# Narrow chunks woven between wide ones, eight gate blocks as steps of the first head segments, early loads for the first head

## The edit

- The blocks are listed anew: index blocks stand between the k and v blocks, and the eight gate blocks of the delta heads (`late_gate`) leave the projection.
- The pieces of the projection are now chunks: behind each wide chunk come narrow chunks of the blocks beside it, with the two narrow blocks of the last two wide blocks at the end. VectorE empties the narrow banks in place of ScalarE. The index units go 4 to each of 12 wide pieces in place of 6 to each of 8, and the selection steps stand at chosen pieces.
- The eight gate blocks run as 32 steps `G_chunk` and 8 steps `G_out` of the first two head segments, out of `own`, which is now kept past the projection; `Z_silu` does their SiLU.
- The head's convolved rows (`yk`, `yv`, `yq`) and the gate weights lie in the projection's work region. The first head's rows and two gate chunks are loaded while the projection still runs. `FIRST_ORDER` and `ORDER` are listed anew, and `promptS`, `W4`, `xn` and `junk` lie in `own`.

```diff
-    order = [("keys", 0, C_KI), ("kv", 0, C_K)]
-    order += [("index", j, C_QI + j * P) for j in range(8)]
-    order += [("kv", j, C_K + j * P) for j in range(1, 4)]
+    order = [("keys", 0, C_KI)]
+    for j in range(2 * KV):
+        order += [("kv", j, C_K + j * P), ("index", 2 * j, C_QI + 2 * j * P), ("index", 2 * j + 1, C_QI + (2 * j + 1) * P)]
     for j in range(H):
         order += [("conv", j, C_B + (H + j) * P), ("own_conv", j, C_B + j * P), ("own_plain", j, C_Q + j * P)]
     for j in range(H):
-        order += [("conv", H + j, C_B + (2 * H + j) * P), ("own_gate", j, C_Z + j * P), ("own_gate", H + j, C_ZB + j * P)]
-    return order
+        order += [("conv", H + j, C_B + (2 * H + j) * P), ("own_gate", j, C_Z + j * P)]
+    return order + [("late_gate", j, C_ZB + j * P) for j in range(H)]
...
+RAW = 6
+REGION_SIZES = [SEQ, 512, 512, SEQ + LS, LS, CONV_IN, CONV_OUT, IH // 2 * OWN] + [CK * P] * RAW
+REGION_AT = np.cumsum([0] + REGION_SIZES).tolist()
+SAMPLE_FROM = SEQ + HIST
+OSAMPLE_FROM = P + HIST
+ROW, QROW = SAMPLE_FROM + P, OSAMPLE_FROM + P
+LATE_EARLY, LATE_TILES = 2, 7
...
-        narrow_bank, rel_bank = bank[3:5], bank[5:8]
+        square_bank, narrow_bank, rel_bank = bank[5:8], (bank[5], bank[7]), (bank[3], bank[4], bank[6])
...
-        pieces = []
-        for s, (kind, j, _) in enumerate(BLOCKS):
-            pieces += [("wide", s, c) for c in range(NCH)] if s in WIDE else [("narrow", s, 0)]
+        pieces = [("wide", 0, c) for c in range(NCH)]
+        behind_last = []
+        for s, end in zip(WIDE[1:], WIDE[2:] + LATE[:1]):
+            beside = [("narrow", n, c) for n in range(s + 1, end) for c in range(NCH)]
+            if s in WIDE[-2:]:
+                behind_last, beside = behind_last + beside, []
+            skipped = NCH // 2 if s == WIDE[1] else 0
+            each = len(beside) // (NCH - skipped)
+            for c in range(NCH):
+                pieces += [("wide", s, c)] + beside[each * max(c - skipped, 0):each * max(c + 1 - skipped, 0)]
+        pieces += behind_last
+        assert len(pieces) == NCH * (len(WIDE) + len(NARROW))
...
-        UNITS_AT = 6
-        index_from = [i for i, p in enumerate(pieces) if p[0] == "wide" and p[1] == WIDE[2]][0]
-
-        EACH = 1
+        UNITS_AT, UNIT_PIECES = 4, 12
...
+        selects_from = piece_of[WIDE[FIRST_CONV + UNIT_PIECES // NCH], 0]
+        select_pieces = [i for i in range(selects_from, len(pieces)) if (i - piece_of[WIDE[wide_before(i)], 0]) in ((2, 3, 4, 5, 7, 8) if wide_before(i) < FIRST_CONV + H else (1, 2, 3, 4, 5, 6))][:SELECTIONS]
...
+                    if wide_number(n) == GATES_ROWS + 3:
+                        sp.wait_ge(sums_out, 1)
+                        sp.dma_start(scratch["sums"], sum_rows).then_inc(sums_stored, 16)
+                        sp.wait_ge(masks_ready, 2)
+                        sp.dma_start(scratch["mask"], mask[:, :]).then_inc(extra_stored, 16)
+                        sp.dma_start(scratch["smask"], smask[:, :]).then_inc(extra_stored, 16)
+                        sp.wait_ge(sums_stored, 16)
+                        sp.wait_ge(gates_exped, 3)
+                        sp.wait_ge(wide_stored, 16 * (FIRST_CONV + H + 1))
+                        for i in range(2):
+                            sp.wait_ge(own_stored[i], 16)
+                        load_early(sp)
...
+                    if kind == "wide" and NCH <= wide_number(i) + AHEAD < len(wide_pieces):
+                        high_part(wide_number(i) + AHEAD)
...
-                            pe.wait_ge(evacuated, 3 * (w - 1) + g + 1)
+                            pe.wait_ge(evacuated, (0 if w == 2 else 3 * (w - 1)) + g + 1)
...
+                def narrow_evacuate(s):
+                    kind, j, _ = BLOCKS[s]
+                    o, n = narrow_of(s), stored_number(s)
+                    of = narrow_bank[o % 2]
+                    dve.wait_ge(piece_steps, steps_after[piece_of[s, NCH - 1]])
+                    if kind == "index":
+                        V.tensor_copy(qi[:, j, :], of[:, 0:OWN]).then_inc(narrow_out, 1)
+                        return
                     if n >= 2:
                         dve.wait_ge(own_stored[n % 2], 16 * (n // 2))
+                    if kind != "own_conv":
+                        V.tensor_copy(oy[n % 2][:, 0:OWN], of[:, 0:OWN]).then_inc(narrow_out, 1)
+                        return
+                    V.tensor_copy(obuf[:, 0:HIST + P], of[:, BACK - HIST:BACK + P])
+                    V.tensor_copy(obuf[:, HIST + P:2 * HIST + P], cw[:, j, 0:HIST])
+                    V.tensor_copy(obuf[:, 2 * HIST + P:], of[:, BACK + P:OWNX]).then_inc(narrow_out, 1)
+                    dve.wait_ge(narrow_out, o + 1)
+                    V.tensor_copy(own_tails[:, j, 0, :], obuf[:, P:P + HIST])
+                    V.tensor_copy(own_tails[:, j, 1, :], obuf[:, OWN_IN - HIST:])
                     convolve(oy[n % 2][:, :], obuf, j, OWN_OUT, oconvolved)
...
+    ("A_logits", 0), ("O_part", 0), ("D_keys", 0), ("D_keys", 1), ("A_bias", 0), ("E_read", 0), ("E_state", 0), ("G_chunk", 0), ("O_part", 1),
+    ("D_gram", 0), ("G_chunk", 1), ("D_decay", 0), ("D_gram", 1), ("D_product", 0), ("G_chunk", 2), ("D_decay", 1), ("N_turn", 0), ("E_read", 1),
+    ("D_gram", 2), ("G_chunk", 3), ("U_queries", 0), ("D_product", 1), ("O_part", 2), ("E_state", 1), ("D_decay", 2), ("D_product", 2), ("G_out", 0),
+    ("P_square", 0), ("G_chunk", 4), ("O_part", 3), ("N_turn", 1), ("E_read", 2), ("N_turn", 2), ("G_chunk", 5), ("O_part", 4), ("P_square", 1),
...
+    ("V_turn", 0), ("G_chunk", 0), ("G_chunk", 1), ("G_chunk", 2), ("N_turn", 0), ("N_turn", 1), ("N_turn", 2), ("V_turn", 1), ("N_turn", 3),
+    ("N_turn", 4), ("G_chunk", 3), ("V_turn", 2), ("A_logits", 0), ("A_bias", 0), ("A_logits", 1), ("A_bias", 1), ("A_max", 0), ("A_exp", 0),
+    ("A_turn_p", 0), ("V_turn", 3), ("N_squares", 0), ("A_turn_p", 1), ("V_turn", 4), ("G_out", 0), ("G_chunk", 4), ("A_values", 0), ("G_chunk", 5),
+    ("G_chunk", 6), ("N_norms", 0), ("N_gates", 0), ("A_scale", 0), ("A_turn_o", 0), ("G_chunk", 7), ("G_out", 1), ("R_rows", 0), ("G_chunk", 8),
+    ("G_chunk", 9), ("G_chunk", 10), ("G_chunk", 11), ("G_out", 2), ("G_chunk", 12), ("G_chunk", 13), ("G_chunk", 14), ("G_chunk", 15), ("G_out", 3),
 ]
-BEHIND = {"R": -1, "N": -1, "D": 0, "A": -1, "U": 0, "F": 1, "E": 2, "P": 3, "O": H, "V": -1}
-
-HEADS = {"U": (UNIT_HEAD,), "O": range(2), "V": (0,)}
+BEHIND = {"R": -1, "N": -1, "D": 0, "A": -1, "U": 0, "F": 1, "E": 2, "P": 3, "O": H, "V": -1, "G": -1, "Z": 1}
...
+def load_late(eng, io, place, n, loaded):
+    eng.dma_start(place, io["w_in"][LATE[n // NCH], :, n % NCH * CK:(n % NCH + 1) * CK, :]).then_inc(loaded, 16)
...
+                def load_gate(n):
+                    if n >= len(late):
+                        sp.wait_ge(gate_steps, n - len(late) + 1)
+                    load_late(sp, io, late[n % len(late)], n, gate_loaded[n % len(late)])
+                def next_gate(g, k):
+                    n = g * LATE_CHUNKS // 2 + k + len(late)
+                    if n < LATE_CHUNKS:
+                        load_gate(n)
+                    if n == LATE_CHUNKS + len(late) - 1:
+                        sp.wait_ge(gate_steps, LATE_CHUNKS)
+                        sp.dma_start(K["sampleS"][:, :, :], io["state_delta"]).then_inc(sample_loaded, 16)
...
+                load_gate(LATE_EARLY)
+                load_gate(LATE_EARLY + 1)
+                for to, of in ((K["kT"][:, :, :], wide[1:1 + KV, :, 0:TOK].rearrange("n p t -> p n t")), (K["qa"][:, :, :], own_of(O_QA)),
+                               (K["mask"][:, :], scratch["mask"]), (K["za"][:, :, :], own_of(O_ZA))):
+                    sp.dma_start(to, of).then_inc(attention_loaded, 16)
+                load_rows(0)
+                for n in range(LATE_EARLY + 2, len(late)):
+                    load_gate(n)
+                load_y(1)
+                for to, of in ((K["kS"][:, :, 0:PAST], io["cache_k_T"]),
+                               (K["kS"][:, :, PAST:LS], wide[1:1 + KV, :, SEQ:TOK].rearrange("n p t -> p n t")),
+                               (K["vC"][:, :, :, :], io["cache_v"]), (K["smask"][:, :], scratch["smask"]),
+                               (K["gnw"][:, :], io["gnorm_w"])):
+                    sp.dma_start(to, of).then_inc(kept_loaded, 16)
+                run({"G_chunk": next_gate, "D_product": blocks_and_next, "D_inverse": lambda h, _k: store_blocks(h)})
...
+                def gate_chunk(g, k):
+                    n = g * LATE_CHUNKS // 2 + k
+                    j, c = divmod(n, NCH)
+                    if c == 0 and j >= 2:
+                        pe.wait_ge(gate_out, j - 1)
+                    pe.wait_ge(gate_loaded[n % len(late)], 16 * (n // len(late) + 1))
+                    for i in range(CK):
+                        kk = c * CK + i
```

(85 more changed lines are left out.)

299 lines of the change are left out of this document (134 added, 165 removed).

## What the kernel has to compute

```python
h = _rmsnorm(x, norm_w)
q_a, k_a, v_a, z_a, q_i, k_i, w_i, qkv_b, z_b, a_b, b_b = _split_proj(h @ w_in)
# A: indexer scores choose min(256, L/4) keys of each query, softmax attention over them
o_a = _dsa_attention(q_a, q_i, w_i * IDX_SCALE, k_all, v_all, ki_all, P) * jax.nn.silu(z_a)
# B: causal convolution of width 4 and SiLU on q, k, v, then the gated delta rule in chunks of 64
conv_out, new_conv = _causal_conv(qkv_b, conv_state, conv_w)
q_b, k_b, v_b = jnp.split(jax.nn.silu(conv_out), [HEADS_B * DK_B, 2 * HEADS_B * DK_B], axis=-1)
o_b, s_new = _gated_delta(_l2norm(q_b) * DK_B ** -0.5, _l2norm(k_b), v_b, g, beta, delta_state, 64)
o_b = _rmsnorm(o_b, gnorm_w) * jax.nn.silu(z_b)
y = x + jnp.concatenate([o_a, o_b], axis=-1) @ w_out          # and a final RMSNorm
```

## Baseline

| | before |
|---|---|
| median of 3 runs | 1192.26 us (1180.32, 1192.26, 1247.82) |
| profiled execution | 1184.61 us, span 1182.6 us on the slowest core (core 6; the others 1144.9 to 1177.1 us) |
| PE, PEld busy | 1060.6 us (90%), 982.7 us (83%) |
| DVE, ACT, POOL busy | 503.1, 306.2, 315.7 us |
| mean granted clock by core | 0.952 (core 6) to 0.969 |
| HBM | 113.34 MB read, 17.70 MB written |

### Its profile

The page is one execution under the profiler, slowest core; times in us unless marked ns, Lnnn a source line. Parts: engine busy times, 40 slices in busy tenths (PEclk is TensorE's granted clock), DMA queues, the critical chain, the costliest instruction groups (busy, mean ns, idle before and its releaser), DMA issues. The chain is left out here.

```text
span 1182.6 us, 18864 instructions; the slowest of 8 cores (1144.9 to 1182.6 us)
## 1 busy us (share of the span) xinstructions
PE 1060.6 (90%) x7495; PEld 982.7 (83%) x7503; DVE 503.1 (43%) x980; ACT 306.2 (26%) x760; POOL 315.7 (27%) x453
## 2 busy tenths in 40 slices
PE   5888999999999999999999999657899999989887
PEld 4687766999999999998999999645788888879787
DVE  5640144345677783222121122316366666634312
ACT  6610233111111111111031111053455554411001
POOL 3410111221111111111111111115566666730011
PEclk9999999999999999999999999867799999999977
DMA  7438410433344444443234444472212222053741
GB/s 209 170 120 213 123 48 1 131 100 102 114 112 113 130 110 122 121 133 107 79 115 131 130 115 118 122 234 64 70 32 70 71 70 66 13 149 101 233 172 41
DMA packets 86955, 132.28 MB, mean 112 GB/s; under 512 B 28700, under 2 KB 41540, under 8 KB 86740
## 3 DMA queue, kind: packets, MB, share of 16 engines
q1 hardware_dynamic: 78580, 117.16, 35.2%
q10 hardware_dynamic: 8288, 13.91, 3.5%
HBM read 113.34 MB, written 17.70 MB: 111 GB/s over the span
## 5 line engine op out<-in xcount | busy, mean ns | idle before, releaser
L519 PE MATMUL bank<-hH,wL 128*128 128x344 f32 (+1 forms) x960 | 312.3, 325 | 22.3 <-POOL wL L342 22.3
L520 PE MATMUL bank<-hL,wH 128*128 128x344 f32 (+1 forms) x960 | 310.4, 323 | 0.0
L521 PE MATMUL bank<-hH,wH 128*128 128x344 f32 (+1 forms) x960 | 308.3, 321 | 0.0
L342 POOL TENSOR_TENSOR wL<-region,wH 128x512 fp32r<-128x512 f32 x84 | 111.6, 1329 | 581.6 <-ACT wH L366 581.2
L519 PEld LDWEIGHTS bank<-hH,wL 128*128 128x128 f32 x960 | 182.1, 190 | 30.1 <-POOL wL L342 26.4
L520 PEld LDWEIGHTS bank<-hL,wH 128*128 128x128 f32 x960 | 182.1, 190 | 0.1
L521 PEld LDWEIGHTS bank<-hH,wH 128*128 128x128 f32 x960 | 181.9, 189 | 0.0
L542 PE MATMUL bank<-own,region 128*128 128x144 f32 (+1 forms) x1280 | 168.9, 292 | 12.5 <-DMA region<-in_w_in 11.5
L542 PEld LDWEIGHTS bank<-own,region 128*128 128x128 f32 x1280 | 163.6, 193 | 16.5 <-DMA region<-in_w_in 11.2
L653 DVE TENSOR_TENSOR region<-bank,inv_rms 128x344 f32<-128x344 f32 (+1 forms) x47 | 24.0, 518 | 309.8 <-PE bank L521 297.2
L366 ACT ACTIVATE wH<-region 128x512 fp32r<-128x512 f32 x84 | 52.8, 629 | 265.8 <-PE bank L521 183.7
(11 more groups left out here) (276 smaller groups left out, 1634.0 us busy)
## 6 DMA issues: line engine op xcount, KB each, us to landing
region<-in_w_in SPq DMA_DIRECT2D x244, 256.0 KB, 4.4
wide_scratch<-region ACTq DMA_DIRECT2D x16, 521.5 KB, 3.7
region<-in_x_T SPq DMA_DIRECT2D x16, 520.0 KB, 5.8
shared_yv<-in_w_out SPq DMA_DIRECT2D x10, 512.0 KB, 5.4
shared_yk<-in_w_out SPq DMA_DIRECT2D x10, 512.0 KB, 4.9
shared_decays<-sums_scratch SPq DMA_DIRECT2D x8, 576.0 KB, 4.4
shared_yk<-wide_scratch SPq DMA_DIRECT2D x8, 521.5 KB, 4.1
shared_yv<-wide_scratch SPq DMA_DIRECT2D x8, 521.5 KB, 4.6
```

What stands on the lines that cost most here:

```text
L342: pool.tensor_tensor(wL[m % 2][:, :, :], raw[slot(s * NCH + c)][:, :, :], wH[m % 2][:, :, :].bitcast(F32), ALU.subtract).then_inc(low_read ...
L519: pe.matmul(o, wL[m % 2][:, k, :], hH[:, kk, a:b], start=first, stop=False)
L520: pe.matmul(o, wH[m % 2][:, k, :], hL[:, kk, a:b], start=False, stop=False)
L521: last = pe.matmul(o, wH[m % 2][:, k, :], hH[:, kk, a:b], start=False, stop=end)
```

## Timing with the edit

Change in run time: -4.4%.

| | before | after |
|---|---|---|
| median | 1187.96 us (with one more run beside the changed kernel) | 1133.32 us |
| profiled execution, slowest core | 1184.61 us, span 1182.6 us | 1130.92 us, span 1129.1 us |
| spans of the cores | 1144.9 to 1182.6 us | 1114.0 to 1129.1 us |
| PE, DVE busy | 1060.6 us (90%), 503.1 us (43%) | 1042.7 us (92%), 523.3 us (46%) |

The ratio of after to before is 0.9559, with a 95% interval of 0.9493 to 0.9625: 4.4% faster. Each median counts one execution that fell into a slower state of the chip (1247.82 and 1236.89 us); the ratios of this document leave such executions out, and the others average 1185.4 us before and 1133.1 us after, 52 us apart.

The account below looks back on a forecast made before the run. PE was taken to bound the projection, with nobody full for long between it and the steady heads. 32 - 12 + 15 + 4 - 4 = 35 us, from about 1186 to 1151 us, range 1124 to 1180 us.

Parts of the forecast that it names:

- the term for PE's waits: Projection: weaving spreads the ring's loads, taking away half of PE's waits for low parts (22.3 us) and weights (11.5 us), 15 us.
- the one for the moved gate blocks: Eight narrow blocks leave the projection, 32 us; 10 to 15 us come back as steps in the first two head segments.
- The clock: Between projection and steady heads: the moved gate steps' activity should raise the mean clock above 0.76.
- The early loads: Border to the first head: early rows save 4 us of the 12.8 us wait; v and two gate chunks still load late.
- exposed evacuations: Projection: wide banks emptied with only two narrow chunks as cover, and VectorE taking narrow evacuations, cost 4 us.
- The later heads stay as they are: Later heads: their 323 us, with PE busy 289.84 us, do not change.
- The feared case: First head segments: gate steps return one for one, 8 MB of weights adding 29 us before attention; about 1190 us, not faster.

Follow-up runs that it names:

- the two later sets: Follow-up executions: four variants of the changed kernel together on one chip, then two more on one chip, each time with the kernel before.

## Review

### Why the prediction was right, and which of its steps missed

The forecast was 1151 us, faster by over 2%, from a sum of 35 us; the ratio is 0.9559, a gain of 4.4% or 52 us (medians 1133.32 against 1187.96 us). The direction was right and the time lies in the range of 1124 to 1180 us. The sum was 17 us short: the term for PE's waits was far too small and the one for the moved gate blocks too large. That these two errors partly cancelled is luck.

**The main cause of the gain is the order of the narrow chunks.** Before, a wide block's two narrow blocks stood behind it, eight chunks in a row; now two narrow chunks stand behind each wide chunk. With the narrow chunks put back in rows of eight the kernel took 1171.38 us, ratio to before 0.9871 instead of 0.9559: 37 us more than the changed kernel. Some 6 us of these were a side effect of that experiment, a wait of GpSimd for the selection's mask; with it removed, and eight narrow chunks still in a row, the ratio was 0.9821, so the rows of eight cost 31 us by the ratios and 27 us in the projection by the median of the cores (649.7 against 622.5 us). With rows of four instead, one narrow block behind the second wide chunk and one behind the fourth, the ratio was 0.9537, nothing left of the cost.

The mechanism: a load can go out once the piece six places ahead has left its buffer. For the wide chunk behind eight narrow ones, five narrow chunks are then left, 5 x 1.0 us of PE's time, while that chunk needs 4.1 us from issue to landing, 0.63 us of ScalarE and 1.29 us of GpSimd, 6.0 us in sum; one in the kernel before took 7.2 us, and PE stood. With rows of four one wide chunk of 5.7 us and a part of another lie between as well, and the load goes out 12.6 us ahead or more. Supply by bytes is a part of it: with rows of eight and half the bytes in the narrow chunks the projection took 645.2 instead of 657.8 us.

**The step that missed most: half of PE's waits, 15 us, for the weave.** The prediction took half of the 22.3 us of waits for low parts and 11.5 us for narrow weights. Nearly all went: 2.3 us of the first and nothing of the second are left. And the waits were not the whole price. On the slowest core the projection fell by 75.5 us; 32 us are the blocks moved out, and of the other 43.5 us only 30.4 us are idle PE (34.8 us before, 4.4 us now). The remaining 13 us were busy time. A part is the clock: behind some of the short waits the granted clock of the kernel before fell to 0.50, the lower level of 1.2 GHz, for some 17 us of the projection in all (columns: PE, PEld, DVE, ACT, POOL, granted clock, DMA share, GB/s):

```profile
427.60:430.80 3.20, 3.20 (x13) 3.20 (x12) 3.10 (x6) 0.00 (x0) 0.69 (x1) 0.50 0.76 216
560.70:567.30 6.60, 5.94 (x20) 5.94 (x21) 0.00 (x0) 0.62 (x1) 1.88 (x2) 0.50 0.52 153
```

The projection after has some 3 us of it. At half speed that is about 9 us lost before and 2 us now, by estimate, so 7 of the 13 us. The other 6 us fit the 29 waits before against 3 now: each ends a row of overlapping matmuls and begins another (in the kernel before, the first behind the wait that ended at 393.68 us took 0.43 us, the next 0.32 us), which an estimate puts at 0.2 to 0.3 us a wait. The slowest core also waited more than the others: the gain beyond the moved blocks was 43.5 us there and about 35 us by the median of the cores (689.8 less 622.5, less 32 us).

**The gate blocks gave less than was said.** The prediction counted 32 us out and 12 us back, 20 us net. With the eight gate blocks back in the projection the kernel took 1147.89 us, ratio 0.9664, so the move is worth 12.5 us: 30.7 us left the projection and 17.8 us came back in the first head's stretch. On the slowest cores the gate steps brought 28 us of PE work into that stretch, and its idle time fell only from 27.1 to 18.4 us. The idle time was there, but the lists place steps in a fixed order, and the largest hole, 12.2 us at the border, stayed empty, since it begins before the first V step (the first use of v), which stands ahead of all gate steps. One gate step even waited 5.3 us for its own weights. The clock did rise, as forecast: 0.71 before, 0.84 after, and 0.74 with the gate steps taken out again.

**The early loads: the size was about right, the place was not.** The prediction took 4 us off the wait of 12.8 us for the first head's rows. Before, PE waited twice, 12.8 us for the rows and 5.3 us for v. The changed kernel uses v first and waits once, 12.2 us, for v, which is still loaded after the projection. With the rows and two gate chunks loaded late the border was 11.6 us by the median, no wider, but PE waited another 4.8 us for the first gate weights, the first head's stretch grew from 107.0 to 113.0 us, and the ratio was 0.9607 instead of 0.9559, 5.7 us. What the early loads save is the second wait, not the first.

**VectorE's new work cost little.** The 4 us held against the change for exposed evacuations are 2.1 us of waits for a bank, on two occasions. The kernel with the late loads, whose projection is otherwise the same, had 7.3 us in four such waits on its slowest core.

**"The later heads stay as they are" was not quite so.** From the first solve to the output they take 6.1 us more by the median (273.2 to 279.3 us), in all variants of the changed kernel 3.8 us or more. Its lists and its memory are both new; which of the two it is was not tried and stays open.

The terms as measured, 31 us for the order, 12.5 us for the gate blocks and 5.7 us for the early loads, sum to 49 us of the measured 52 us. They were taken back one at a time, and the sum hides what was not tried apart: about 8 us by which the projection is shorter for other reasons (649.7 us with rows of eight, against 689.8 less 32 us), and the 6.1 us that the later heads lost. The feared case, in which the gate steps come back one for one with a full queue, did not happen, though the queue is busier: the DMA share of the first head's stretch went from 0.39 to 0.54.

### What to carry to other kernels

Where pieces of very unequal time share one ring of buffers, count the look-ahead in time and not in buffers: the sum of the consumer's times over the pieces still ahead when a buffer comes free (five with six buffers) must cover load, conversion and queueing of the next one, and it is smallest right behind a run of short pieces. It is enough to break the run so that one or two long pieces fall into the ring; a finer weave brought nothing more here (0.9537 with runs of four, 0.9559 with the full weave). Price a row of small waits above its sum: here 13 us of busy time went with 30.4 us of idle time, about half of them, by estimate, the cost of stretches at a granted clock of 0.50. Before moving loads ahead of a border, look for what else is waited for there: here the wait passed to the next load in line.

### What the runs showed of the hardware

In the kernel before, four of the eight cores (2, 3, 6 and 7) ran the last output matmuls at a granted clock of 0.81. On the slowest, from 1137 to 1170 us with PE busy throughout:

```profile
1137.00:1170.00 33.00, 33.00 (x225) 33.00 (x225) 3.95 (x13) 4.20 (x13) 8.20 (x13) 0.81 0.16 60
```

In the kernel after, the slowest core ran them at 1.00:

```profile
1092.00:1116.00 24.00, 24.00 (x198) 24.00 (x198) 3.35 (x11) 3.55 (x11) 7.06 (x11) 1.00 0.11 43
```

The same matmul took 322 ns there and 286 ns here. The output stage took 51.6 us against 45.7 us on the slowest cores, at a mean clock of 0.79 against 0.93 while its matmuls ran, so 5.9 us of the 53.5 us between the two profiled spans lie in this clock. The 0.81 was seen in the profiled run of before only, in none of the seven others, and what brings it on was not tried; the change to the kernel is not shown to be the reason. The Trainium skill, page "TensorE: Matmul & The Clock Gate", Part 1, tells of a limit of current that grants 13/16 of the clock, 0.8125, to a whole die once three of its cores run dense matmuls. The value agrees with the 0.81. The reach does not: cores 0, 1, 4 and 5 of the same dies ran their last output matmuls at 1.00, for 32 us each with PE busy throughout, and all eight cores had 1.00 through 623 us of the projection after, with PE busy for 613 to 619 us of it.

A second point is how even the cores became. They run the same program and share the memory; with runs of eight their projections took 678.3 to 698.8 us, with runs of four 617.1 to 618.0 us. Once every wait for a load was covered, the spread between the cores no longer reached the end of the projection. The heads still spread them: the spans after run from 1114.0 to 1129.1 us. In the timed executions that the ratios count, the slowest core lay 15 us above the median of the cores before (thirteen executions of the two later sets) and 10 us after (four), so some 5 of the 52 us are this evenness, by estimate.
